# Gate/up weight slabs of 512 gate columns, then 512 up columns, in a float32 decoder trunk

## The edit

A gate/up chunk is now 512 wide: two slabs of gate columns (upper and lower half of the rows of the weight), then two of up columns. There are 7 chunks instead of 14 and as many slabs as before. Each row of a slab is 512 adjacent numbers instead of two runs of 256. The row order is the plain one, so the norms ahead of both SwiGLUs write plain rows, and the router's weight is loaded plain. In an expert, gate has bank 0 and up bank 1; silu, product and both splits of the hidden part work on 512 columns; the four transposes of the chunk before come between the two slabs of the next gate; both halves of the scatter come in chunk 0. In the dense SwiGLU the banks are 4 and 5 for gate and 6 and 7 for up, and TensorE's wait for the last product is gone.

```diff
-GU_CHUNKS = FF // 256
+GU_CHUNKS = FF // SN
...
-FFN_SLABS = 2 * GU_CHUNKS + 2 * DOWN_GROUPS
+FFN_SLABS = 4 * GU_CHUNKS + 2 * DOWN_GROUPS
...
-        m_sg = place("m_sg", [P, 2, 256])
-        m_h = place("m_h", [P, 2, 256])
+        m_sg = place("m_sg", [P, 2, SN])
+        m_h = place("m_h", [P, 2, SN])
...
                 for j in range(GU_CHUNKS):
-                    for kh in range(2):
-                        v = w[kh * SK * P:(kh + 1) * SK * P, :]
-                        v = v.rearrange("(p k) (a f) -> p (k a) f", p=P, a=2)
-                        load(v[:, :, j * 256:(j + 1) * 256], True)
+                    for a in range(2):
+                        for kh in range(2):
+                            load(square(w, kh, slice(a * FF + j * SN, a * FF + (j + 1) * SN)))
...
-            for j in range(GU_CHUNKS):
+            for j in range(2 * GU_CHUNKS):
...
-            pool.dma_start(w_rt[:, :, :].rearrange("p (a k) e -> p a k e", a=2),
-                           moe_w_router[0].rearrange("(a p k) e -> p a k e", p=P, k=SK)).then_inc(s_wrt, 16)
+            pool.dma_start(w_rt[:, :, :], moe_w_router[0].rearrange("(k p) e -> p k e", p=P)).then_inc(s_wrt, 16)
...
                 done.step(2)
                 act.wait_ge(s_free, done.now())
-                if j >= 2:
-                    act.wait_ge(s_gu, j - 1)
-                nc.scalar.activation(f_sg[:, j % 2], bank[4 + 2 * (j % 2)][:, :], ACT.Silu).then_inc(s_silu, 1)
-                act.wait_ge(s_gu, j + 1)
-                nc.scalar.activation(f_hi[:, 2 * j:2 * j + 2].rearrange("p a t -> p (a t)"), f_h[:, j % 2],
-                                     ACT.Copy).then_inc(s_fhi, 1)
+                for half in range(2):
+                    if j >= 1:
+                        act.wait_ge(s_gu, 2 * j + half - 1)
+                    nc.scalar.activation(f_sg[:, half], bank[4 + half][:, :], ACT.Silu).then_inc(s_silu, 1)
+                done.step(2)
+
+            def gated_hi(j):
+                for half in range(2):
+                    act.wait_ge(s_gu, 2 * j + half + 1)
+                    k = slice(4 * j + 2 * half, 4 * j + 2 * half + 2)
+                    nc.scalar.activation(f_hi[:, k].rearrange("p a t -> p (a t)"), f_h[:, half],
+                                         ACT.Copy).then_inc(s_fhi, 1)
 
             for j in range(GU_CHUNKS):
+                ahead()
+                if j >= 1:
+                    gated_hi(j - 1)
                 ahead()
                 ahead()
                 gate(j)
+                ahead()
+            gated_hi(GU_CHUNKS - 1)
...
                     act.wait_ge(s_mread, c[s_mread].now(1 if j >= 2 else 0))
-                    nc.scalar.activation(m_sg[:, j % 2], bank[j % 2][:, 0:256],
-                    ACT.Silu).then_inc(s_msilu, c[s_msilu].step())
+                    nc.scalar.activation(m_sg[:, j % 2], bank[0][:, :], ACT.Silu).then_inc(s_msilu, c[s_msilu].step())
                     c[s_mread].step()
+                    done.step(2)
 
                 def hidden_hi(j):
                     c[s_mT].step()
                     act.wait_ge(s_mT, c[s_mT].now())
-                    nc.scalar.activation(m_hi[:, 2 * j:2 * j + 2].rearrange("p a s -> p (a s)"),
-                                                         bank[2 + j % 2][:, 0:256],
-                                                         ACT.Copy).then_inc(s_mhi, c[s_mhi].step())
+                    nc.scalar.activation(m_hi[:, 4 * j:4 * j + 4].rearrange("p a s -> p (a s)"), bank[2 + j % 2][:, :],
+                                         ACT.Copy).then_inc(s_mhi, c[s_mhi].step())
 
                 for j in range(GU_CHUNKS):
                     ahead()
                     ahead()
-                    silu(j)
                     if j >= 1:
                         hidden_hi(j - 1)
-                    if j == 4:
+                    ahead()
+                    silu(j)
+                    ahead()
+                    if j == 2:
...
-            def norm(adjacent=False):
-
...
                     for t in range(TT):
-                        normed, plain, gain = hn[:, t, cols], h[:, t, cols], gains[:, cols]
-                        if adjacent:
-                            normed = normed.rearrange("q (k p) -> q k p", k=SK)
-                            plain = plain.rearrange("q (p k) -> q k p", k=SK)
-                            gain = gain.rearrange("q (p k) -> q k p", k=SK)
-                        nc.vector.scalar_tensor_tensor(out=normed, in0=plain, scalar=rstd[:, t:t + 1], in1=gain,
+                        nc.vector.scalar_tensor_tensor(out=hn[:, t, cols], in0=h[:, t, cols],
...
-            norm(adjacent=True)
+            norm()
...
 
             def gated(j):
-                dve.wait_ge(s_silu, j + 1)
-                if j >= 2:
-                    dve.wait_ge(s_flo, j - 1)
-                nc.vector.tensor_tensor(f_h[:, j % 2], f_sg[:, j % 2], bank[4 + 2 * (j % 2) + 1][:, :],
-                                        ALU.mult).then_inc(s_gu, 1)
+                done.step(4)
+                dve.wait_ge(s_free, done.now())
+                for half in range(2):
+                    dve.wait_ge(s_silu, 2 * j + half + 1)
+                    if j >= 1:
+                        dve.wait_ge(s_flo, 2 * j + half - 1)
+                    nc.vector.tensor_tensor(f_h[:, half], f_sg[:, half], bank[6 + half][:, :],
+                                            ALU.mult).then_inc(s_gu, 1)
 
             for j in range(GU_CHUNKS):
-                ahead()
-                ahead()
+                for _ in range(4):
+                    ahead()
                 gated(j)
             for _ in range(2 * DOWN_GROUPS - 1):
                 ahead()
-            done.step(FFN_SLABS - 2)
...
             with dve.Fori(0, turns) as item:
                 c.enter(ITEM, item)
+                done.enter(item, FFN_SLABS)
 
                 def hidden(j):
+                    done.step(4)
+                    dve.wait_ge(s_free, done.now())
                     c[s_msilu].step()
                     dve.wait_ge(s_msilu, c[s_msilu].now())
                     dve.wait_ge(s_mT, c[s_mT].now(1 if j >= 2 else 0))
-                    nc.vector.tensor_tensor(m_h[:, j % 2], m_sg[:, j % 2], bank[j % 2][:, 256:512],
-                                                              ALU.mult).then_inc(s_mread, c[s_mread].step())
+                    nc.vector.tensor_tensor(m_h[:, j % 2], m_sg[:, j % 2], bank[1][:, :],
+                                            ALU.mult).then_inc(s_mread, c[s_mread].step())
                     c[s_mT].step()
 
                 def hidden_lo(j):
-                    k = slice(2 * j, 2 * j + 2)
+                    k = slice(4 * j, 4 * j + 4)
                     c[s_mhi].step()
                     dve.wait_ge(s_mhi, c[s_mhi].now())
                     nc.vector.tensor_tensor(
-                        m_lo[:, k].rearrange("p a s -> p (a s)"), bank[2 + j % 2][:, 0:256],
+                        m_lo[:, k].rearrange("p a s -> p (a s)"), bank[2 + j % 2][:, :],
                         m_hi[:, k].rearrange("p a s -> p (a s)").bitcast(F32),
                         ALU.subtract).then_inc(s_mlo, c[s_mlo].step())
 
                 for j in range(GU_CHUNKS):
                     ahead()
                     ahead()
-                    hidden(j)
                     if j >= 1:
                         hidden_lo(j - 1)
+                    ahead()
+                    if j == 0:
+                        add_expert(0, (6, 7))
+                    ahead()
+                    hidden(j)
+                    if j == 0:
+                        add_expert(1, (6, 7))
                     if j == 1:
-                        add_expert(0, (6, 7))
-                    if j == 2:
-                        add_expert(1, (6, 7))
-                    if j == 3:
                         dve.wait_ge(s_putT, c[s_putT].now())
                         for t in range(TT):
...
+                done.step(2 * DOWN_GROUPS)
+                done.leave(turns)
...
             for j in range(GU_CHUNKS):
-                if j >= 2:
-                    pe.wait_ge(s_gu, j - 1)
-                by_features([bank[4 + 2 * (j % 2) + n] for n in range(2)])
-            pe.wait_ge(s_gu, GU_CHUNKS)
+                if j >= 1:
+                    pe.wait_ge(s_silu, 2 * j)
+                by_features((bank[4], bank[5]))
+                if j >= 1:
+                    pe.wait_ge(s_gu, 2 * j)
...
                     pe.wait_ge(s_mlo, c[s_mlo].now(1 if j >= 2 else 0))
-                    for a in range(2):
+                    for a in range(4):
...
                 for j in range(GU_CHUNKS):
-
-                    for kh in range(2):
-                        b = next_slab()
-                        for kl in range(SK):
-                            k = kh * SK + kl
```

(50 more changed lines are left out.)

## What the kernel has to compute

```python
def swiglu(hn, w_gate_up, w_down):          # (1024, 7168), (3584, 1024)
    g, u = jnp.split(hn @ w_gate_up, 2, axis=-1)
    return (jax.nn.silu(g) * u) @ w_down

def moe_swiglu(hn, w_router, w_gate_up, w_down):
    ...
    for e in range(N_EXPERTS):
        y = y + gates[..., e:e + 1] * swiglu(hn, w_gate_up[e], w_down[e])
    return y

for i in range(DEPTH):
    ...
    hn = rmsnorm(h, ffn_norm[i])
    h = h + (swiglu(hn, ...) if i % 2 == 0 else moe_swiglu(hn, ...))
```

## Baseline

| | before |
|---|---|
| median of 3 executions | 1789.68 us (1789.64 to 1789.9) |
| the profiled execution's own time | 1790.88 us |
| its span in the profile | 1788.8 us |
| TensorE matmul (PE) busy | 1731.9 us, 97% |
| VectorE (DVE) busy | 1271.3 us, 71% |
| ScalarE (ACT) busy | 1070.1 us, 60% |
| chain that ended last | PE 95%, DVE 3%, ACT 1%, issue 1%, DMA 1% |
| expert gate/up slabs | 224 transfers of 1024 KB, 7.4 us each from issue to landing |
| expert down slabs | 112 transfers of 1024 KB, 7.3 us each |
| DMA packets under 2 KB | 314305 of 384398 |

### One profiled run, no edit

The page is one execution under the profiler, slowest core; times in us unless marked ns, Lnnn a source line. Parts: engine busy times, 40 slices in busy tenths (PEclk is TensorE's granted clock), DMA queues, the critical chain, the costliest instruction groups (busy, mean ns, idle before and its releaser), DMA issues.

```text
span 1788.8 us, 25803 instructions
## 1 busy us (share of the span) xinstructions
PE 1731.9 (97%) x9766; PEld 1487.7 (83%) x9766; DVE 1271.3 (71%) x1096; ACT 1070.1 (60%) x1037; POOL 48.1 (3%) x87
## 2 busy tenths in 40 slices
PE   7999999899999899789999999999999999999997
PEld 7999998699998888578888888888888888888885
DVE  5444454554444544579899899898998998998997
ACT  4444443444443455457677777677777776776775
POOL 1000000001100011100000000000000000000000
PEclk9999999999999999999999999999999999999999
DMA  9533432255555433269999999999999999999992
GB/s 333 184 119 120 136 122 95 71 180 186 189 187 190 142 130 118 72 199 354 342 348 362 349 348 370 341 348 378 332 348 364 348 356 354 348 364 347 348 373 106
DMA packets 384398, 460.73 MB, mean 258 GB/s; under 512 B 7105, under 2 KB 314305, under 8 KB 384337
## 3 DMA queue, kind: packets, MB, share of 16 engines
q1 hardware_dynamic: 383584, 457.21, 77.1%
q0 software_dynamic: 752, 2.65, 0.4%
HBM read 458.78 MB, written 1.05 MB: 257 GB/s over the span
## 4 chain that ended last, share of the span: by engine, by line
PE 95%; DVE 3%; ACT 1%; issue 1%; DMA 1%; DVEq 0%; SPq 0%; ACTq 0%
PE bank L1132 92%; PE bank L1501 1%; PE bank L1268 1%; ACT w_hi L473 1%; DMA raw<-in_dil_w_in 1%; DVE hn L788 0%; PE bank L1233 0%; DVE w_lo L744 0%; ACT hn L480 0%; DVE newton L765 0%; DVE a_s L852 0%; DVE nmax L857 0%; ACT a_s L531 0%; DVE x_lo L796 0%; ACT a_pT L541 0%
## 5 line engine op out<-in xcount | busy, mean ns | idle before, releaser
L744 DVE TENSOR_TENSOR w_lo<-raw,w_hi 128x2048 fp32r<-128x2048 f32 x436 | 998.3, 2292 | 314.1 <-ACT w_hi L473 298.9
L473 ACT ACTIVATE w_hi<-raw 128x2048 fp32r<-128x2048 f32 x436 | 835.4, 1916 | 212.1 <-PE bank L1132 207.9
L1132 PE MATMUL bank<-w_hi,g_hi 128*128 128x512 f32 x896 | 356.3, 398 | 1.5 <-DVE g_lo L1025 1.5
L1132 PE MATMUL bank<-w_lo,g_hi 128*128 128x512 f32 x896 | 352.6, 394 | 0.0
L1132 PE MATMUL bank<-w_hi,g_lo 128*128 128x512 f32 x896 | 350.7, 391 | 0.0
L1132 PE MATMUL bank<-x_hi,w_hi 128*128 128x256 f32 x960 | 275.3, 287 | 1.6 <-DVE x_lo L796 1.6
L1132 PE MATMUL bank<-x_hi,w_lo 128*128 128x256 f32 x960 | 272.6, 284 | 0.0
L1132 PE MATMUL bank<-x_lo,w_hi 128*128 128x256 f32 x960 | 272.5, 284 | 0.0
L1132 PEld LDWEIGHTS bank<-w_hi,g_lo 128*128 128x128 f32 x896 | 168.6, 188 | 35.2
L1132 PEld LDWEIGHTS bank<-w_lo,g_hi 128*128 128x128 f32 x896 | 168.3, 188 | 35.4
L1132 PEld LDWEIGHTS bank<-w_hi,g_hi 128*128 128x128 f32 x896 | 168.3, 188 | 35.4 <-issue 1.7
(11 more groups left out here) (180 smaller groups left out, 1692.3 us busy)
## 6 DMA issues: line engine op xcount, KB each, us to landing
raw<-in_moe_w_gate_up SPq DMA_DIRECT2D x224, 1024.0 KB, 7.4
raw<-in_moe_w_down SPq DMA_DIRECT2D x112, 1024.0 KB, 7.3
raw<-in_dil_w_in SPq DMA_DIRECT2D x36, 1024.0 KB, 4.9
raw<-in_ffn_w_gate_up SPq DMA_DIRECT2D x28, 1024.0 KB, 5.3
raw<-in_ffn_w_down SPq DMA_DIRECT2D x14, 1024.0 KB, 5.0
raw<-in_sb_w_qkv SPq DMA_DIRECT2D x12, 1024.0 KB, 5.1
raw<-in_dil_w_out SPq DMA_DIRECT2D x4, 1024.0 KB, 4.9
raw<-in_sb_w_out SPq DMA_DIRECT2D x4, 1024.0 KB, 5.0
```

The lines of the kernel that those rows point to most:

```text
L473: nc.scalar.activation(w_hi[:, b], raw[:, a], ACT.Copy).then_inc(s_hi, c[s_hi].step())
L744: nc.vector.tensor_tensor(w_lo[:, b], raw[:, a], w_hi[:, b].bitcast(F32), ALU.subtract).then_inc(s_split, c[s_split].step())
L1132: return nc.tensor.matmul(*a, **k)
```

## Expected

The prediction took TensorE to bound the expert stage, with 0 us gained there; 3.1 us from the norms plus 1.4 from the wait gave 4.5, so 1789.7 - 4.5 = 1785.2, rounded to 1785 us, range 1781 to 1789.

## On the chip

Run time stayed within half a per cent, down by 0.21%.

| | before | changed |
|---|---|---|
| median | 1789.9 us (9 executions, 1789.64 to 1794.43) | 1786.82 us (9 executions, 1785.81 to 1788.96) |
| profiled execution: its time, its span | 1790.88 us, 1788.8 us | 1788.15 us, 1786.1 us |

The ratio is 0.9979, with a 95% interval from 0.9970 to 0.9988. The expert gate/up slabs now land in 5.3 us instead of 7.4, and the packets fell from 384398 to 255372, yet almost nothing of that is in the time.

A forecast was written before the change was run, and what follows sets the result against it.

The forecast's parts named there:

- TensorE bounds the expert stage: Expert stage, from about 780 us to the end: TensorE paces it, 5.72 us for two slabs, with all matmuls and transposes kept.
- the 512-column work is worth 0 us: Expert stage: fewer, longer silu, product and split instructions and longer DMA rows lie off the path, so 0 us.
- The single banks don't make TensorE wait: Expert chunks: one bank each for gate and up; a product 0.2 us late in 56 chunks would add 11 us, giving 1796.
- The room: Expert chunk: product ends some 2.2 us after the up slabs, transposes due 2.75 us after them, leaving half a microsecond.
- The wait for the last dense product, 1.4 us: Between dense gate/up and down products: TensorE's wait for the last product disappears, saving 1.4 us.
- Two strided norms of 4.30 us become plain ones of 2.74, so 3.1 us: Both feed-forward norms: plain rows shorten each norm's four pieces, saving 2 x 1.56 = 3.1 us on the path.
- TensorE sits idle for the whole norm: Feed-forward norms: TensorE idles during the strided norm's 4.30 us, so the 1.56 us saved per norm counts in full.

## Review

### Why the prediction was nearly right, and what it missed

**The main cause.** The kernel became 3.1 us faster (1789.9 to 1786.82 us) because the norms ahead of both SwiGLUs write plain rows and because TensorE no longer waits for the last dense product. With these two alone, and the old slabs of 256 + 256 columns, the kernel took 1786.96 us against 1790.42 us of the kernel before on that chip: the whole effect. The changed kernel with both put back took 1791.77 us (ratio to the kernel before 0.9998 to 1.0016): the 512-column slabs, silus, products and splits bring nothing, and whether they cost a microsecond can't be told.

**TensorE bounds the expert stage, and the 512-column work is worth 0 us: right.** Half the silu, product and split instructions and a transfer's landing of 5.3 instead of 7.4 us left the stage from the first expert matmul to the last norm at 1003.66 us in one trace of the changed kernel and 1003.22 in the other, against 1003.54. VectorE was busy 15 us less and waited more: its idle time ahead of its splits rose from 314.1 to 342.8 us. An engine that TensorE already outlasts gives nothing back when it gets faster.

**The single banks don't make TensorE wait: right.** The strongest way to a slower kernel was a product that comes too late for the transposes in the next gate chunk, at 0.2 us per chunk. A chunk takes 11.43 us, against two old ones of 5.72, and no such wait stands in the trace. The room was forecast as half a microsecond, and it is that small: the product ended 0.45 us before the transposes that read it began.

**The wait for the last dense product, 1.4 us: right as far as can be seen.** It is gone in every kernel without it and no wait replaces it. The dense part, from its first matmul to the next norm, took 242.05 to 242.52 us in the three traces with the wait and 239.93 to 241.09 in the five without, a difference of the means of 1.6. Taken out alone it gave 0.6 us by the medians, with an interval of the ratio from a gain of 2.3 to a loss of 0.9 us.

**Two strided norms of 4.30 us become plain ones of 2.74, so 3.1 us: the term that was mis-sized.** VectorE's part came out exactly. The step that failed is that TensorE sits idle for the whole norm: its 16 transposes follow VectorE piece by piece, beside the last three pieces, and what counts is when they are done. They took 4.21 us before and 3.60 us afterwards, and ended 1.17 us behind VectorE's last piece before and 1.76 us behind it afterwards. TensorE had idled 5 us ahead of them, and the granted clock was 0.50 (1.2 GHz). The gather of 32 such matmuls took 3.74 us at the full clock and 6.58 almost wholly at half, so by estimate 16 take 1.9 us or 3.3, and at half clock the faster VectorE leaves them little to gain; no run here held the clock up in this stretch. The distance from the start of the norm's chain to the first dense matmul fell from 7.45 - 7.53 us in the strided kernels to 6.56 - 6.61 in the plain ones: 0.9 us, not 1.56. Ahead of the router, from the first piece to the first expert matmul, the kernels with the old slabs took 21.71 and 21.87 us with strided rows and 21.04 and 20.99 with plain ones: 0.8 us. The kernels with the new slabs took 23.71 us with strided rows and 22.54 and 21.26 with plain ones. The Trainium skill, "TensorE: Matmul & The Clock Gate", Part 1, says that the default state is throttled and activity releases it; the trace of the changed kernel agrees: the granted clock was 0.50 from 356 to 358 us, in the middle of these transposes, and 1.00 from 360 us on.

**Missed: what the clock does in the routing.** TensorE idles in short stretches there (2.6 us ahead of the rank matmuls, 1.15 ahead of the gather), and the gather, which began at 765.95 us, ran at a granted clock of 0.50 up to 771 us: 6.48 us in all, where the trace before has 5.35, partly at the full clock. That gave back 1.1 us of the expected gain. With 27 needless matmuls in the idle stretches the clock stayed at 1.00 and the gather took 3.74 us. The whole kernel took 1785.8 us with them and 1786.56 us without, on one chip, 0.8 us by the medians and 2.5 by the means. The intervals of the two ratios overlap, but ten of eleven runs without them are slower than each of the seven with them, so a gain is likely and its size isn't settled. Executions of the same kernel differ too: from the first piece of the norm ahead of the router to the first expert matmul one trace of the changed kernel has 22.5 us and another 21.3. The slow gather isn't mere chance of that kind, though: it took 6.48 to 6.58 us in all three traces with the new slabs and no added matmuls, and 5.35 to 6.20 in the four with the old ones. What in the change brings this about was not isolated.

**Missed: a collision on VectorE.** Ahead of the router, a VectorE instruction on 2 numbers per partition took 2.19 us in the four traces with the old slabs, beside two GpSimd memsets of 0.97 us each. In both traces of the changed kernel it took 0.32 us, and the norm's pieces began 1.3 us sooner. The new slabs aren't the reason as such: in two other kernels with them it took 2.38 us. With the old slabs the first memset began 0.04 us after that instruction. With the new ones GpSimd's issue of the router's weight ahead of it takes 0.97 us instead of 0.78, and the memset began 0.22 to 0.24 us after the instruction, in the two traces with 0.32 us and in the two with 2.38 us alike. So what decides is not shown; all this was read from the traces and not isolated. The Trainium skill, "SBUF — State Buffer", section "SBUF: two separate sides", states that VectorE and GpSimd share one port pair as an exclusive lock: whichever starts first, a VectorE instruction in a 2-port mode or a GpSimd instruction, holds it for its whole length, and the other waits. The trace before agrees in that VectorE's instruction ended 0.3 us after the second memset. It differs in that, by the records, VectorE had started 0.04 us ahead of the first memset, and no trace shows the mode of an instruction.

**The sum.** 4.5 us were forecast and 3.1 measured, which the range from 1781 to 1789 holds. The wait's 1.4 us stands; the norms' 3.1 us should have been about 0.9 for the dense one and 0.8 for the other, 1.7 in all, and 1.4 + 1.7 = 3.1. The clock's loss of 1.1 us in the gather and the collision's gain of 1.3 us were in no term and nearly cancel in the profiled execution, which is luck: either alone would have moved the result by over a third of the effect. The change is 0.17% by the medians and 0.21% by the ratio, on the border between a faster kernel and one within 0.2%.

**What stays open.** By the medians the norms alone gave 0.7 us, the wait alone 0.6 and both 3.5 (by the means 1.1, 0.8 and 3.1). Each of these has an uncertainty of about 1.6 us. The traces point to chance: from the start of the norm ahead of the dense SwiGLU to the last norm, the plain norms alone are 1.14 us shorter than before, the kernel without the wait 2.01 and the one with both 3.40, so there the savings add up. The part ahead of it took 350.05 to 352.68 us in the four kernels with the old slabs, which are alike up to there, and runs of one kernel lie up to 6.7 us apart. These are single traces, and whether the clock makes one small saving undo another stays open. Open too is the cost of the new slabs: with both savings put back, the trace of the changed kernel is 2.2 us longer over that distance than that of the kernel before, 2.0 of it between the norm's first piece ahead of the router and the first expert matmul.

### What to carry to other kernels

Ask of each saving whether the engine that paces the stage is shortened. Here half the small instructions and faster transfers were worth nothing beside a saturated TensorE, while the strided rows of two norms and one leftover wait were worth all that was gained. Of a shortened producer only so much counts as the consumer can follow; price the consumer at the clock that it has after its idle time, not at its full one. When the effect is a few microseconds and runs scatter by as much, compare the same stretch in several traces as well as the medians.

### What the runs showed of the hardware

- Added work shortened what followed it: with 27 matmuls more in TensorE's idle stretches the gather of 32 matmuls took 3.74 instead of 6.48 us, since the granted clock stayed at 2.4 GHz instead of 1.2. The whole kernel became 0.8 us shorter by the medians and 2.5 by the means, and the intervals of the two ratios overlap.
- VectorE's norm pieces (128x512, float32) took 4.30 us for four with strided rows and 2.74 with plain ones.
- Weight slabs of 1 MB with rows of 2 KB landed in 5.3 us in the expert stage, those with rows of 1 KB in 7.4; the down slabs, whose rows were not changed, also fell, from 7.3 to 5.1. In the dense SwiGLU, where the DMA engines were busy 55 to 60% of the time instead of over 90%, the same change of rows took the gate/up slabs from 5.3 to 5.1 us only.
- A VectorE instruction on 2 numbers per partition took 0.17 us with GpSimd idle. Beside two GpSimd memsets it took 2.19 to 2.38 us in six traces and 0.32 in two.
